# Hybrid encoder layer on eight cores: the transposes of both norms move from TensorE to DMA transfers

### What is the reference?

```python
def encoder_layer(x, mem, ...):
    h = rms_norm(x, g_mix)                       # x: 4096 x 1024 per core
    qa, ka, va, qb, kb, vb, qm, gate_logits = split(h @ w_in)      # 1024 x 8960
    oa = banded_attention(norm(qa), norm(ka), va, ...)
    ob = dilated_attention(norm(qb), norm(kb), vb, ...)
    mk, mv = split(rms_norm(mem, g_mem) @ w_mem_kv)
    om = memory_attention(norm(qm), norm(mk), mv)
    y_br = einsum('nsbc,bcd->nsbd', stack([oa, ob, om]), w_branch)
    gates = sigmoid(gate_logits + b_gate)
    x = x + sum(gates * y_br, branches) @ w_out
    h2 = rms_norm(x, g_mlp)
    return x + square(relu(h2 @ w_up)) @ w_down  # 1024 x 4096, 4096 x 1024
# rms_norm(x, g) = x * rsqrt(mean(x*x, -1) + 1e-6) * g
```

### Which lines change?

For both norms one VectorE instruction now scales a row block and multiplies by the gain, which is loaded as a row and broadcast to 128 partitions (`gx`, `gml`). The first norm's result `xn` (a ring of four instead of two) is transposed by an SBUF to SBUF transfer from SyncE's queue straight into `hT`; the four `s_ht` semaphores, one per slot of the ring, count its landings, and TensorE waits on them. The second norm's result `h2` is stored as it is, row by row, into `sH2`, and the MLP's load of a tile transposes while loading. TensorE's transposes, the drains of their banks, the identity matrix and ScalarE's scaling of `h2` are gone, as is GpSimd's scaling of `xn`. In the merge, VectorE's part for row j-1 stands ahead of `wout` of row j instead of behind it.

```diff
 # plan, merge
         for j in range(n_rows):
             t, s = divmod(j, 4)
+            if j >= 1:
+                put("h2n", j - 1)
             put("wout", t, s)
-            if j >= 1:
-                put("h2tr", j - 1)
             merge_step()
...
 # TensorE
-                if kind == "xtr":
-                    j, = key
-                    b = xtr_bank(j)
...
-                    for kc in range(8):
-                        h = pe.transpose(out=bank_t[b][:, kc, :], in_=xn[j % 2][:, kc * 128:(kc + 1) * 128],
-                                         identity=ident[:])
-                    h.then_inc(s_xtr, 1)
...
                     if u.kind != "va":
-                        q.wait_ge(s_ht, 36 if mem else 4 * u.t + 4)
+                        ring_landed(q, s_ht, 36 if mem else 4 * u.t + 4)
...
                         if u.kind == "va":
-                            q.wait_ge(s_ht, 4 * u.t + s + 1)
+                            q.wait_ge(s_ht[s], 16 * (u.t + 1))
...
-                elif kind == "h2tr":
...
-                    for kc in range(8):
-                        h = pe.transpose(out=bank_t[b][:, kc, :], in_=h2[j % 2][:, kc * 128:(kc + 1) * 128],
-                                         identity=ident[:])
...
-                                      rhs=h2Tt[t % 2][:, :, kc, :], start=kc == 0, stop=kc == 7)
+                        h = pe.matmul(bank[b][:, :], lhsT=wup[:, kc, c * 128:(c + 1) * 128], rhs=h2Tt[t % 2][:, kc, :],
+                                      start=kc == 0, stop=kc == 7)
...
 # ScalarE
-                    act.activation(out=h2[j % 2][:], in_=x, func=AF.Copy, scale=st3[:, 2, j:j + 1]).then_inc(s_h2, 1)
...
 # VectorE
+                if kind == "xn":
                     j, = key
+                    q.wait_ge(s_gx, 16 if j < 32 else 32)
+                    q.wait_ge(s_ht[j % NXN], 16 * (j // NXN))
+                    q.wait_ge(s_xrs, no_xrs[j])
+                    dve.scalar_tensor_tensor(out=xn[j % NXN][:], in0=xt[j % NX][:], scalar=stt[:, 2, j:j + 1], in1=gx[:],
+                                             op0=ALU.mult, op1=ALU.mult).then_inc(s_xn, 1)
...
+                elif kind == "h2n":
                     j, = key
...
+                    dve.scalar_tensor_tensor(out=h2[j % NH2][:], in0=xr[j % NXR][:], scalar=st3[:, 2, j:j + 1], in1=gml[:],
+                                             op0=ALU.mult, op1=ALU.mult).then_inc(s_h2, 1)
...
 # GpSimd
-                elif kind == "xn" and key[0] >= 1:
...
-                    pool.tensor_scalar(out=xn[j % 2][:], in0=xt[j % NX][:], scalar1=stt[:, 2, j:j + 1], scalar2=1.0,
-                                       op0=ALU.mult, op1=ALU.mult).then_inc(s_xnp, 1)
...
 # SyncE
+            sp.dma_start(out=gx[:], in_=gr_d[0:1, :].to_broadcast([128, D])).then_inc(s_gx, 16)
...
+                elif kind == "xtr":
+                    j, = key
+                    dst = (hT[j // 4] if j < 32 else mhT)[:, :, j % 4 * 128:j % 4 * 128 + 128]
+                    q.wait_ge(s_xn, j + 1)
+                    sp.dma_start(out=dst, in_=xn[j % NXN][:], transpose=True).then_inc(s_ht[j % NXN], 16)
+                    if j == 31:
+                        sp.dma_start(out=gx[:], in_=gr_d[1:2, :].to_broadcast([128, D])).then_inc(s_gx, 16)
...
-                    sp.dma_start(out=H2T[j // 4, :, j % 4, :], in_=h2s[j % NHS][:].rearrange("p c t -> p (c t)")
-                                 ).then_inc(s_h2st[j % NHS], 16)
+                    q.wait_ge(s_h2, j + 1)
+                    sp.dma_start(out=H2[128 * j:128 * (j + 1), :], in_=h2[j % NH2][:]).then_inc(s_h2st[j % NH2], 16)
...
                     ring_landed(q, s_h2st, 4 * (t + 1))
-                    sp.dma_start(out=h2Tt[t % 2][:].rearrange("p s c t -> p s (c t)"), in_=H2T[t]).then_inc(s_hl[t % 2], 16)
+                    sp.dma_start(out=h2Tt[t % 2][:], in_=H2[TT * t:TT * (t + 1), :], transpose=True).then_inc(s_hl[t % 2], 16)
```

More of the change, by code:

```diff
@@ L36 @@
 NX = 8
+NXN = 4
 NSQ = 3
@@ L47 @@
 NXR = 4
-NHS = 3
+NH2 = 4
 W_HALVES = ("qa", "kb0")
@@ L240, in build_program @@
     par_d = dt_in("params", [128, P_N])
-    ident_d = dt_in("ident", [128, 128], BF16)
     wa_d = dt_in("wa_tab", [128, 8, 2, 256], BF16)
@@ L246, in build_program @@
     ws_d = dt_in("ws_tab", [128, 2, 4, 64], BF16)
+    gr_d = dt_in("g_rows", [3, D])
     y_d = nc.dram_tensor("y", [NT, D], F32, kind="ExternalOutput").ap()
@@ L257, in build_program @@
     RD = dt_s("sRD", [NTT, 4, TT], F32)
-    H2T = dt_s("sH2T", [NTT, 128, 4, 8 * 128])
+    H2 = dt_s("sH2", [NT, D])
     WU = dt_s("sWU", [D, 4096])
@@ L292, in build_program @@
         par = place("par", [128, P_N], F32, 0)
-        ident = place("ident", [128, 128], BF16, 0.5)
         ones128 = place("ones128", [128, 128], BF16, 0.75)
@@ L308, in build_program @@
         mhT = place("mhT", [128, 8, NMEM], BF16, 186)
-        xn = ring("xn", 2, [128, D], BF16, 194, 2)
+        xn = ring("xn", NXN, [128, D], BF16, 106, 2)
+        gx = place("gx", [128, D], F32, 201)
         sqj = place("sqj", [128, D], BF16, 198)
@@ L348, in build_program @@
         xr = ring("xr", NXR, [128, D], F32, 166, 4)
-        h2 = ring("h2_", 2, [128, D], BF16, 182, 2)
-        sqj3 = place("sqj3", [128, D], BF16, 186)
-        h2s = ring("h2s", NHS, [128, 8, 128], BF16, 188, 2)
+        gml = place("gml", [128, D], F32, 182)
+        h2 = ring("h2_", NH2, [128, D], BF16, 186, 2)
+        sqj3 = place("sqj3", [128, D], BF16, 194)
         wdn = place("wdn", [128, 32, D], BF16, 2)
@@ L356, in build_program @@
         upT = place("upT", [128, 32, TT], BF16, 154)
-        h2Tt = [place("h2Tt0", [128, 4, 8, 128], BF16, 198), place("h2Tt1", [128, 4, 8, 128], BF16, 186)]
+        h2Tt = [place("h2Tt0", [128, 8, TT], BF16, 198), place("h2Tt1", [128, 8, TT], BF16, 186)]
         rl = ring("rl", 2, [128, TT], F32, 194, 2)
@@ L578, in build_program @@
             put("grow", m)
+        put("gload")
         for j in range(NXR):
@@ L632, in build_program @@
                 put("up", t, c)
-                if t == 0 and c == 2:
-                    put("h2tr", n_rows - 1)
+                if t == 0 and c == 0:
+                    put("h2n", n_rows - 1)
                     put("h2store", n_rows - 1)
@@ L700, in build_program @@
                     no_xrs[j] = no[item]
-        s_par, s_ident, s_const, s_half, s_sinke = (sem("s_" + n) for n in
-                                                           ("par", "ident", "const", "half", "sinke"))
+        s_par, s_const, s_half, s_sinke = (sem("s_" + n) for n in ("par", "const", "half", "sinke"))
         s_xt = sems("s_xt", NX)
@@ L707, in build_program @@
         s_wh = sems("s_wh", 2)
-        s_xsq, s_xln, s_xrs, s_xnd, s_xnp, s_xtr, s_ht = (sem("s_" + n) for n in
-                                                          ("xsq", "xln", "xrs", "xnd", "xnp", "xtr", "ht"))
+        s_xsq, s_xln, s_xrs, s_xn = (sem("s_" + n) for n in ("xsq", "xln", "xrs", "xn"))
+        s_ht = sems("s_ht", NXN)
+        s_gx = sem("s_gx")
         s_proj, s_sqa, s_cp, s_sqd, s_va, s_ss, s_ln, s_rs, s_qk = (sem("s_" + n) for n in
@@ L733, in build_program @@
         s_gr = sems("s_gr", NG)
-        s_xr, s_y3, s_h2st = sems("s_xr", NXR), sems("s_y3", NXR), sems("s_h2st", NHS)
-        s_y, s_yg, s_z1, s_z, s_wa, s_res, s_sq3, s_ln3, s_rs3, s_h2, s_h2tr, s_h2c = (sem("s_" + n) for n in
-            ("y", "yg", "z1", "z", "wa", "res", "sq3", "ln3", "rs3", "h2", "h2tr", "h2c"))
+        s_xr, s_y3, s_h2st = sems("s_xr", NXR), sems("s_y3", NXR), sems("s_h2st", NH2)
+        s_y, s_yg, s_z1, s_z, s_wa, s_res, s_sq3, s_ln3, s_rs3, s_h2, s_gml = (sem("s_" + n) for n in
+            ("y", "yg", "z1", "z", "wa", "res", "sq3", "ln3", "rs3", "h2", "gml"))
         s_wup, s_wdn = sems("s_wup", 4), sems("s_wdn", 4)
@@ L740, in build_program @@
         s_up, s_relu, s_upt, s_dn, s_fin = (sem("s_" + n) for n in ("up", "relu", "upt", "dn", "fin"))
-        n_xn = 36 - 1
         def ring_landed(queue, ring_sems, n):
@@ L771, in bank_taken @@
             return (s_vcp, fill_v_no[f]) if f in fill_v_no else (s_tanh, fill_g_no[f])
-        def xtr_bank(j):
-            return 5 + j % 3 if j < 4 else 7
         gate_no = {fills[n]: k for k, n in enumerate(gates)}
@@ L942, in tensor_program @@
                 kind, key = item[0], item[1:]
-                if kind == "xtr":
-                    j, = key
-                    b = xtr_bank(j)
[L946 to L951, removed]
-                    for kc in range(8):
-                        h = pe.transpose(out=bank_t[b][:, kc, :], in_=xn[j % 2][:, kc * 128:(kc + 1) * 128],
-                                         identity=ident[:])
-                    h.then_inc(s_xtr, 1)
-                    freed[b] = [(s_ht, j + 1)]
-                elif kind == "proj":
+                if kind == "proj":
                     ui, = key
@@ L1040, in tensor_program @@
                         freed[4 + half] = [(s_res, 2 * (4 * t + s) + half + 1)]
```

(51 more changed lines are left out.)

### What did one profiled run look like?

The page is one execution under the profiler, slowest core; times in us unless marked ns, Lnnn a source line. Parts: engine busy times, 40 slices in busy tenths (PEclk is TensorE's granted clock), DMA queues, the critical chain, the costliest instruction groups (busy, mean ns, idle before and its releaser), DMA issues.

```text
span 2565.9 us, 44549 instructions; the slowest of 8 cores (2545.9 to 2565.9 us)
## 1 busy us (share of the span) xinstructions
PE 2492.5 (97%) x14524; PEld 1193.3 (47%) x14524; DVE 1296.5 (51%) x2102; ACT 1134.5 (44%) x1968; POOL 383.5 (15%) x452
## 2 busy tenths in 40 slices
PE   6998999999999999999998999999999999999999
PEld 3553444444444445555554444444444444444444
DVE  4775568887655445655666867641322313132231
ACT  5775677777676764565552222340211202021120
POOL 2221000000000012232335655500000000000000
PEclk9999999999999999999999999999999999999999
DMA  7789765564344577667687999792020111202010
GB/s 171 168 186 159 153 142 126 119 136 116 100 110 111 165 217 190 175 195 233 207 261 243 287 309 320 247 321 73 16 77 25 58 42 42 82 9 74 25 41 34
DMA packets 225890, 369.79 MB, mean 144 GB/s; under 512 B 37956, under 2 KB 164164, under 8 KB 219236
## 3 DMA queue, kind: packets, MB, share of 16 engines
q1 hardware_dynamic: 190868, 294.04, 36.7%
q0 software_dynamic: 34800, 72.89, 15.4%
HBM read 282.40 MB, written 148.96 MB: 168 GB/s over the span
## 4 chain that ended last, share of the span: by engine, by line
PE 87%; DMA 8%; ACT 2%; issue 1%; DVE 1%; SPq 1%; POOL 0%; ACTq 0%; DVEq 0%; POOLq 0%
PE p_b L1070 17%; PE p_b L1059 17%; PE p_b L976 15%; PE p_b L1012 11%; PE p_b L1009 6%; PE p_b L1024 5%; PE p_b L850 4%; PE p_b L1036 3%; PE p_b L803 3%; PE p_b L990 2%; DMA sGT<-t_gob 2%; DMA y<-t_xr 1%; DMA sQB<-t_sst 1%; DMA t_gr<-sGT 1%; DMA t_wt<-w_mem_kv 1%
## 5 line engine op out<-in xcount | busy, mean ns | idle before, releaser
L976 PE MATMUL p_b<-t_hT,t_wt 128*128 128x512 bf16 x2112 | 502.6, 382 | 11.3 <-DVE t_sst L1258 10.2
L1192 ACT ACTIVATE t_rl<-p_b 128x512 f32<-128x512 f32 x256 | 152.7, 597 | 673.7 <-PE p_b L1059 673.7
L1059 PE MATMUL p_b<-t_h2Tt,t_wup 128*128 128x512 bf16 x2048 | 443.5, 379 | 0.0
L1070 PE MATMUL p_b<-t_wdn,t_upT 128*128 128x512 bf16 x2048 | 443.3, 379 | 0.0
L1012 PE MATMUL p_b<-t_hT,t_wt 128*128 128x512 bf16 x1536 | 363.7, 382 | 6.8 <-ACT t_tgb L1157 6.8
L976 PEld LDWEIGHTS p_b<-t_hT,t_wt 128*128 128x128 bf16 x2112 | 205.9, 98 | 256.2 <-issue 19.2
L1407 DVE TENSOR_TENSOR t_upT<-t_rl 128x512 bf16<-128x512 f32 x256 | 177.1, 692 | 269.8 <-ACT t_rl L1192 269.8
L1070 PEld LDWEIGHTS p_b<-t_wdn,t_upT 128*128 128x128 bf16 x2048 | 200.4, 98 | 241.6
L1059 PEld LDWEIGHTS p_b<-t_h2Tt,t_wup 128*128 128x128 bf16 x2048 | 200.3, 98 | 241.2
L1413 DVE TENSOR_TENSOR t_x<-p_b,t_x 128x512 f32<-128x512 f32 x64 | 44.3, 692 | 391.3 <-PE p_b L1070 391.3
L1157 ACT ACTIVATE t_tgb<-p_b,t_par 128x512 f32<-128x512 f32 x192 | 132.0, 687 | 198.8 <-PE p_b L1012 186.2
(11 more groups left out here) (109 smaller groups left out, 2672.5 us busy)
## 6 DMA issues: line engine op xcount, KB each, us to landing
sGT<-t_gob POOLq DMA_DIRECT2D x192, 128.0 KB, 3.8
t_gr<-sGT SPq DMA_DIRECT2D x64, 384.0 KB, 10.9
t_xt<-x SPq DMA_DIRECT2D x32, 512.0 KB, 6.3
t_xr<-x SPq DMA_DIRECT2D x32, 512.0 KB, 10.2
y<-t_xr SPq DMA_DIRECT2D x32, 512.0 KB, 11.3
t_x<-y SPq DMA_DIRECT2D x32, 512.0 KB, 4.5
y<-t_x SPq DMA_DIRECT2D x32, 512.0 KB, 2.9
t_wt<-w_in POOLq DMA_DIRECT2D x15, 1024.0 KB, 14.4
```

Of the source, the lines that this page charges most:

```text
L976: h = pe.matmul(bank[b][:, :], lhsT=w[:, kc, u.wcol:u.wcol + 128], rhs=src[:, kc, :], **st)
L1059: h = pe.matmul(bank[b][:, :].rearrange("p (s q) -> p s q", s=4), lhsT=wup[:, kc, c * 128:(c + 1) * 128], rhs=h2Tt[t % 2][:, :, kc, :], st ...
L1070: h = pe.matmul(bank[b][:, :], lhsT=upT[:, c, s * 128:(s + 1) * 128], rhs=wdn[:, c, half * 512:(half + 1) * 512], start=c == 0, stop=c == 31)
L1192: act.activation(out=rl[n % 2][:], in_=bank[n % 3][:, :], func=AF.Relu).then_inc(s_relu, 1)
```

### What were the times without the change?

| what | before |
|---|---|
| timed, median of 3 runs | 2573.81 us (2571.68 to 2575.25) |
| profiled execution, span of its slowest core | 2565.9 us |
| spans of its eight cores | 2545.9 to 2565.9 us |
| TensorE busy (PE) | 2492.5 us, 97% |
| TensorE weight loads (PEld, overlap PE) | 1193.3 us, 47% |
| VectorE (DVE) | 1296.5 us, 51% |
| ScalarE (ACT) | 1134.5 us, 44% |
| GpSimd (POOL) | 383.5 us, 15% |
| chain that ended last | PE 87%, DMA 8%, ACT 2%, others 1% or less |

### Faster or slower?

New time over old: 1.0285, so slower.

The changed kernel takes 2647.9 us against 2572.7 us, a ratio of 1.0285 with a 95% interval of 1.0269 to 1.0301: 2.9% slower, 72 to 75 us. The forecast was 2612 us. In some runs the cores of one die are slow, whatever the kernel: one of the changed kernel's four was such (2889.2 us; the other three have a median of 2645.0), the ratios leave such runs out, and the three kernels told last, which had no other runs, are read from the cores of the other die.

The account below looks back on a forecast made before the run. TensorE, busy 97% of the span, was taken to bound the kernel in both places of the change. Transposes removed, tile waits, first tile and MLP's first load: -31 + 56 + 10 + 3 = +38 us, or 2612 us, range 2552 to 2790.

Parts of the forecast that it names:

- 31 us of transposes: First stage and merge: 36 and 32 groups of transposes leave TensorE's path, 68 x 0.45 = about 31 us saved.
- a transfer issued behind the store of the sixth feature unit: First stage: a tile's last row block, queued behind that store, lands near 143 us, 3 us late even at plain-transfer rate.
- 56 had been forecast: First stage: the seven following tiles each wait about 8 us for transposing transfers, 56 us added in all.
- twice the time of a plain one: First stage: a transposing transfer was estimated at about twice a plain one, 10 to 11 us, with DMA engines 70 to 90% busy.
- The 8 us that the forecast gave each tile: First stage: each of the seven tiles after the first waits about 8 us for its slow transposing transfer.
- the first tile: Start of the first stage: no earlier work hides the first tile's transfers, about 10 us added.
- the gain in the merge: Merge: 32 groups of transposes at 0.45 us each leave the chain, part of the about 31 us saved.
- The 3 us for the MLP's first load: MLP: loads hide in phases of over 100 us each, except the first, which adds about 3 us.
- The faster ending that was named: First stage: transfers land as fast as plain ones, stalls shrink to 1 us per tile, about 2557 us; chance of faster 0.24.
- the slow ending: First stage: badly shared engines make 36 transposing transfers of over 20 us in turn the bound; time passes 2780 us.

Follow-up runs that it names:

- the three kernels told last: Changed kernel with rows prepared and x loads earlier, 2674.8 us; that with weight casts moved out of the first stage, 2668.0; changed kernel with only casts moved, 2700.9.

### Why was the prediction right in direction and 36 us too low?

**The main cause.** The transposes of the first norm left TensorE, where eight of them took 0.45 us on the chain and the drain followed at once, for DMA transfers that take about 6 us from issue to landing and stand late in a busy queue. TensorE now stands idle 116.8 us in the first stage instead of 27.2 (core 3), 113.9 of them waiting for these transfers, and the stage ends 94.7 us later. With the second norm alone changed the kernel took 2564.5 us against 2572.7, so everything lost was lost by the first norm. With the row blocks prepared and loaded two to four projection units earlier the stage's end came 46.8 us earlier on core 1 (264.3 instead of 311.1 us), and with the nine transfers that cast later weights to bf16 taken out of the stage as well, another 21.8 us earlier. By the median span of cores 0 to 3 the changed kernel was 89 us behind the kernel before (2640 against 2551), the one with both remedies 15 (2570.6 against 2555.9).

**Right: latency in place of work.** The forecast said that TensorE bounds both places, that 31 us of transposes leave its path, and that a transfer issued behind the store of the sixth feature unit lands after the tile's first matmul needs it. The trace shows just that. In the third tile the last row block is scaled at 88.1 us, its transfer is issued at 92.6 and lands at about 98.2, and TensorE has waited for it since 96.2. The seven following tiles wait 57.8 us in all on core 3; 56 had been forecast.

**Wrong in what that number was made of.** The forecast had a transposing transfer take twice the time of a plain one, 10 to 11 us. It takes 5.4 to 6.1 us in the median of a core, and plain copies of the same bytes in the same places took 5.3 to 6.2, with nearly the same waits; the kernel with them took 2637.2 us against 2645.0. So transposing as such is about a ninth of the loss, 8 of 72 us, and the intervals of the two ratios overlap. The 8 us that the forecast gave each tile came from several row blocks in turn, each a few us late (3.86 and 2.16 us in the third tile), not from one slow transfer: that 57.8 and 56 agree is luck. The Trainium skill, Advanced Engine Details and Errata, section X-Bar Transpose (TRN2), says that transposing DMAs are as fast as regular ones; the landings of the row blocks agree, 5.4 to 6.1 against 5.3 to 6.2 us, while the MLP's transposing loads took 7.6 to 8.3 us against 6.1 to 7.7 for plain ones, 0.2 to 1.9 us longer core by core.

**Mis-sized: the first tile.** It was put at 10 us. The first tile's row blocks were waited for 31.5 us, where their scaling had been waited for 15.1 us before on the same core: 16.4 us more. Its four transfers landed in 10.6 us in the median, among the start's weight loads. The first V matmul after a transfer starts at 20.8 us instead of 17.5, and the one on the last of its four row blocks at 34.6, where the whole V projection of the tile had been over by 21.

**Left out: the memory rows.** The forecast had no term for the wait for the four row blocks of the memory tokens. TensorE waited 24.6 us for them, once. Their four transfers took 17.9 us to land in the median, and issuing one took SyncE's queue up to 11.1 us, at a time when the memory weights of 2 x 1024 KB were loaded too. With the casting transfers gone and the rows earlier 16.0 us of 22.7 stayed on core 1.

**Left out: the clock.** The granted clock was 0.99 up to the end of this stage before and is 0.84 after, as TensorE stands idle for microseconds at every tile: part of the stage runs at 1.2 instead of 2.4 GHz, and a projection matmul of 379 ns takes up to 634. In the last 13 us of the wait for the memory rows the granted clock is 0.50. TensorE is busy 190.6 us against 185.5, though 23.6 busy us of transposes are gone; so the remaining work takes about 5.1 + 23.6 = 28.7 us more. The clock accounts for it: busy time times granted clock is the same for that work, 162.0 x 0.99 = 160 us before and 190.6 x 0.84 = 160 after. That is more than the transposes gave back there.

**Mis-sized: the gain in the merge.** All of the 14.4 us of transposes that left the merge was booked. On core 1 6.0 us arrived in the merge with the second norm alone changed (291.6 against 297.6 us), and about 8 us in the kernel's time; in the changed kernel the merge is 4 to 8 us shorter on every core. With the second norm alone changed the merge's waits for VectorE's gated products grew from 4.6 to 8.3 us on core 1, 7.4 of them in its first 94 us; the 512 KB of the broadcast gain are a new load in the queue then, but their share was not tested. The 3 us for the MLP's first load were not needed: TensorE waited for none of its loads.

**The faster ending that was named** supposed that a transfer as fast as a plain one would leave stalls of 1 us per tile and 2557 us. The row blocks' transfers were that fast, and the kernel was still slower: the place of the issue and the busy engines were enough. Two sums of the forecast do not come out of their own numbers: with the other terms as they stood this ending would be 2573.8 - 31 + 7 + 10 + 3 = 2563 us, and the slow ending, 36 transfers of over 20 us in turn, would take 720 us in a stage of 210, past 3000 us and not just 2780. No run came near 2780.

**What stays open.** The DMA part is shown by its effect: with the casting transfers out of the stage and nothing else moved the stage ended at 280.3 instead of 311.1 us on core 1. It is not split into landing time and issue time; the token rows' median landing fell there from 5.4 to 4.9 us, and from 6.4 to 4.6 with the rows earlier as well. The first norm alone was not run. With both remedies the stage still ends 242.5 - 211.3 = 31 us later than before; 32.6 us of waits in the first tile and 16.0 for the memory rows stand there, and no run tried to remove them.

### What carries over to other kernels?

Work moved from a busy engine to a DMA queue turns a cost of 0.45 us into a latency of about 6, so first ask how far ahead of its use the plan can issue it, and what stands before it in the same queue: here the MLP's loads had a whole phase to hide in and were free, the first norm's transfers had too little. The DMA engines' load in that very stage counts too (21.8 to 30.8 us of the stage on core 1), and so do the places where nothing can run ahead, such as the first tile. The Trainium skill, DMA: Bandwidth & Descriptors, section Rules for kernel authors, says it as "Issue the DMA early, do compute, wait on its semaphore late"; the runs show it, 46.8 us of the stage on core 1.

### What did the runs show of the hardware that was not expected?

Issuing costs the queue itself: a transposing transfer of 128x1024 bf16 holds SyncE's queue 1.2 us at least and 1.4 in the median in the first stage, where a plain copy of the same bytes held it 0.6, and at the memory rows, where the DMA engines' share was 1.1 to 1.2, up to 11.1. The queue there in the changed kernel, core 3:

```profile
266.50 8.21 SPq L1530 DMA_TRANSPOSE t_mhT<-t_xn  x1
274.80 1.05 SPq L1542 DMA_DIRECT2D sQA<-t_sst  x2
275.95 11.12 SPq L1530 DMA_TRANSPOSE t_mhT<-t_xn  x1
287.17 0.84 SPq L1542 DMA_DIRECT2D sQA<-t_sst  x1
288.10 0.78 SPq L1542 DMA_DIRECT2D sKB<-t_sst  x1
288.97 4.83 SPq L1530 DMA_TRANSPOSE t_mhT<-t_xn  x1
```

Two stores stand behind each of the transfers of 8.2 and 11.1 us there, and the last transfer behind all of them. Transposing is not what blocks the queue: with plain copies in the same places the copies held it 0.6 to 1.3 us, but two stores between them 7.1 us and another 6.8, and the last copy began at 289.3 us on core 1 against 292.9 for the last transposing transfer on that core. The clock's share was not expected either: idle gaps of 2 to 5 us at tile starts go with a granted clock of 0.82 to 0.87 over the stretches between, so a wait costs more than its own length.
